# Routing of a mixture-of-experts layer tile by tile, inside the cross output projection

### Which function is being tuned?

```python
x = x + _cross_attn(_rmsnorm(x, g_cross), mem_k, mem_v, w_xq, w_xo)
x = x + _hmoe(_rmsnorm(x, g_ffn), w_grp, b_grp, w_exp, b_exp, w1, w3, w2)

def _hmoe(h, w_grp, b_grp, w_exp, b_exp, w1, w3, w2):
    ...
    glog = (x @ w_grp).astype(jnp.float32) + b_grp.astype(jnp.float32)
    gw, gsel = lax.top_k(jax.nn.softmax(glog, axis=-1), 1)
    ...
    eprob = jax.nn.softmax(elog[jnp.arange(n), gsel], axis=-1)
    ew, esel = lax.top_k(eprob, EXP_TOPK)
    gates = gw[:, None] * ew / jnp.sum(ew, axis=-1, keepdims=True)
    eid = gsel[:, None] * EXP_PER_GROUP + esel
    return _grouped_experts(x, eid, gates, w1, w3, w2).reshape(B, T, D)
    ...
        hmid = jax.nn.silu(xb @ w1[e]) * (xb @ w3[e])
        return hmid @ w2[e]
```

### What was edited?

The raw rows are turned in place of the normed ones; the norm's factor is applied to the logits by row, and its gain `g_ffn` to the router's weights and to the experts' turned input. Logits, choice, rank and table of a tile are worked out while the next tile's projection runs; the table no longer waits for the overflow's share, which is made after the first expert's up projection. The router's weights are loaded earlier, and so is the second expert's block for place 1. The router's small tiles lie over constants of earlier stages. At the start of the kernel the first weight block is loaded in two halves.

```diff
+                if tag == "mk":
+                    sp.dma_start(wslot[n % 2][:, 0:KC // 2, :], src[:, 0:KC // 2, :]).then_inc(w_first_in, 16)
+                    sp.dma_start(wslot[n % 2][:, KC // 2:, :], src[:, KC // 2:, :]).then_inc(w_in[n % 2], 16)
+                    return
                 sp.dma_start(wslot[n % 2], src).then_inc(w_in[n % 2], 16)
...
+            J.wait_filled(sp, "XOsT", 1, 1)
+            sp.dma_start(moe_place(1, 1), moe_chunk(1, 1)).then_inc(moe_in(1, 1), 16)
...
             J.wait_filled(sp, "logit", LAST_HALF[-1])
             sp.dma_start(moe_place(0, 1), moe_chunk(0, 1)).then_inc(moe_in(0, 1), 16)
-            sp.wait_ge(xg_in, 16)
-            sp.dma_start(moe_place(1, 1), moe_chunk(1, 1)).then_inc(moe_in(1, 1), 16)
...
             for n, i in enumerate(LAST_HALF):
+                x, y, row = xr[0:rows(i), i, :], slice(12 + n, 13 + n), hn[n % 2][0:rows(i), :]
                 if n >= 2:
-                    stored_and_turned(n - 2)
-                    J.wait_filled(act, "h3T", LAST_HALF[n - 2], 1)
                     act.wait_ge(rows_out[n % 2], 16 * (n // 2))
                 J.wait_emptied(act, "x2", 1, i)
-                norm_root(12 + n, xr[0:rows(i), i, :])
-            for n in range(3, 5):
-                stored_and_turned(n)
+                st.did(act.activation(row, x, ACT.Square, accum_out=ss[0:rows(i), y]))
+                turned("h3T", i)
+                st.settle(act)
+                act.activation(y0[0:rows(i), y], ss[0:rows(i), y], ACT.Abs_reciprocal_sqrt, scale=1.0 / D, bias=EPS)\
+                    .then_inc(rooted, 1)
+                act.wait_ge(scaled, n + 1)
+                st.did(act.activation(row, x, ACT.Copy, scale=nt[0:rows(i), 2, y]))
+                st.settle(act)
+                act.dma_start(tok_rows[P * i:P * i + rows(i), :], row).then_inc(rows_out[n % 2], 16)
...
+            for n, i in enumerate(LAST_HALF):
+                add_rows("x2", 1, i)
+                if n:
+                    rows_placed(n - 1)
+                turned("h3T", i)
+                row_scale(n)
+                experts_picked(n)
+                if n < NT:
+                    gate_inputs(n)
+            rows_placed(NT)
+            dve.wait_ge(tabled, 1)
+            dve.tensor_scalar(table[:, 0:NE // 2], psum[6][:, 0:NE // 2], float(NONE), None, ALU.add).then_inc(routed, 1)
...
+            def experts_picked(n):
                 i = LAST_HALF[n]
...
+                J.empties(dve.scalar_tensor_tensor(out=lg[0:r, :], in0=J.bank("logit", i)[0:r, 0:40],
+                                                   scalar=nt[0:r, 2, 12 + n:13 + n], in1=R["bias"][0:r, :],
+                                                   op0=ALU.mult, op1=ALU.add), "logit", i)
+                J.wait_emptied(dve, "logit", i)
+                v(dve.max(R["m8"][0:r, :], lg[0:r, 0:8]))
+                v(dve.max_index(i8[0:r, 0, :], R["m8"][0:r, :], lg[0:r, 0:8]))
...
+            for n, i in enumerate(LAST_HALF):
+                rows_of(("x2", 1, i), i, w, oT, {} if n == 0 else {0: lambda: ranked_and_turned(n - 1), 3: lambda: logit(n - 1),
+                                                                   5: lambda: placed_before(n - 1)})
+            ranked_and_turned(NT)
+            into_table(NT - 1)
+            logit(NT)
+            ranks(NT)
+            into_table(NT)
...
             rows_turned(0)
             up(0, 0)
+            overflow_table()
             up(0, 1)
             rows_turned(1)
+            pe.wait_ge(ov_routed, 1)
             down(0, 0)
```

More of the change, by code:

```diff
@@ L213, in plan_jobs, with first_half @@
     add("A", "Os", 1)
-    def summed(what, turn, samples):
+    def first_half(what, samples):
         for i, _ in TILES:
@@ L221, in summed @@
                     add("V", *name)
[L222 to L236, removed]
+    first_half("x1", [("OsT", 1)])
+    for n, i in enumerate(LAST_HALF):
+        add("V", "x1", 1, i)
+        if n >= 2:
+            turned("h2T", [(LAST_HALF[n - 2], 0)])
+    for n in (NT - 1, NT):
+        turned("h2T", [(LAST_HALF[n], 0)])
     for half in range(2):
@@ L263, in plan_jobs @@
     add("V", "XOs", 1, 1)
-    summed("x2", "h3T", [("XOsT", 1, 0), ("XOsT", 1, 1)])
-    add("V", "rank")
-    add("V", "table")
+    first_half("x2", [("XOsT", 1, 0), ("XOsT", 1, 1)])
+    add("V", "x2", 1, LAST_HALF[0])
+    for n, i in enumerate(LAST_HALF):
+        if n:
+            add("V", "rank", n - 1)
+        turned("h3T", [(i, 0)])
+        add("V", "logit", i)
+        if n < NT:
+            add("V", "x2", 1, LAST_HALF[n + 1])
+    add("V", "rank", NT)
     return jobs
@@ L1174, in rows_turned @@
                 act.wait_ge(xt_full, j + 1)
-                act.activation(xT[:, 4:8, :], psum[1].rearrange("p (k t) -> p k t", k=4), ACT.Copy).then_inc(xt_free, 1)
+                for k in range(4):
+                    ins = act.activation(xT[:, 4 + k, :], psum[1][:, P * k:P * (k + 1)], ACT.Copy, scale=gcol[:, 1, 4 + k:5 + k])
+                ins.then_inc(xt_free, 1)
             def gate_exp(j, c):
@@ L1600, in add_rows, with first_half @@
                 J.empties(ins, tag, half, i)
[L1602 to L1606, removed]
+            def first_half(what, meanwhile):
                 for i, _ in TILES:
@@ L1611, in summed, with norm @@
                         meanwhile()
[L1612 to L1627, removed]
+            def norm(n):
+                i = LAST_HALF[n]
+                norm_scale(7 + n, xr[0:rows(i), i, :], hn[(7 + n) % 2][0:rows(i), :])
             dve.wait_ge(xr_in, 32)
             dve.wait_ge(gain_in, 32)
-            summed("x1", "h2T", 7, lambda: out_turned(1))
+            first_half("x1", lambda: out_turned(1))
+            for n, i in enumerate(LAST_HALF):
+                add_rows("x1", 1, i)
+                if n:
+                    norm(n - 1)
+                if n >= 2:
+                    turned("h2T", LAST_HALF[n - 2])
+            norm(NT)
+            for n in (NT - 1, NT):
+                turned("h2T", LAST_HALF[n])
             for half in range(2):
@@ L1709, in _, with lists, row_scale @@
             mem_out(1)
-            lg = rt["lg"].rearrange("p (i n) -> p i n", n=36)
-            def logit(n):
+            R = rt
+            m = R["m"].rearrange("p (k i e) -> p k i e", k=2, i=5)
+            eid, rk = (R[name].rearrange("p (k i) -> p k i", k=2) for name in ("eid", "rk"))
+            ge = R["ge"].rearrange("p (i n) -> p i n", n=NG)
+            def lists(r, n):
+                return iota[0:r, 0:n].unsqueeze(1).to_broadcast([r, 2, n])
+            def row_scale(n):
+                r = rows(LAST_HALF[n])
+                y = slice(12 + n, 13 + n)
+                dve.wait_ge(rooted, 13 + n)
+                root, mean, tmp = y0[0:r, y], ss[0:r, y], [nt[0:r, k, y] for k in range(3)]
+                v(dve.scalar_tensor_tensor(out=tmp[0], in0=mean, scalar=D * EPS, in1=root, op0=ALU.add, op1=ALU.mult))
+                v(dve.scalar_tensor_tensor(out=tmp[1], in0=tmp[0], scalar=-0.5 / D, in1=root, op0=ALU.mult, op1=ALU.mult))
+                dve.scalar_tensor_tensor(out=tmp[2], in0=tmp[1], scalar=1.5, in1=root, op0=ALU.add, op1=ALU.mult)\
+                    .then_inc(scaled, 1)
@@ L1727, in _ @@
[L1727 to L1738, removed]
@@ L1748, in _ @@
-            for i in range(5):
-                ins = dve.tensor_tensor(pr[:, i], lg[:, i, NG:36].rearrange("p (g e) -> p g e", g=NG),
-                                        ohg[:, i, :].unsqueeze(2).to_broadcast([P, NG, EPG]), ALU.mult)
-            v(ins)
-            se = R["se"].rearrange("p (i n) -> p i n", n=8)
-            for i in range(5):
-                ins = dve.tensor_reduce(se[:, i, :], pr[:, i].rearrange("p g e -> p e g"), AX, ALU.add)
-            v(ins)
-            me = R["me"].rearrange("p (i n) -> p i n", n=8)
@@ L1768, in _ @@
-            eid = R["eid"].rearrange("p (k i) -> p k i", k=2)
-            for k in range(2):
-                ins = dve.scalar_tensor_tensor(out=eid[:, k, :], in0=gi, scalar=float(EPG), in1=ek[:, k, :],
-                                               op0=ALU.mult, op1=ALU.add)
-            v(ins)
-            m = R["m"].rearrange("p (k i n) -> p k i n", k=2, i=5)
-            ms = R["ms"].rearrange("p (i n) -> p i n", i=5)
-            for k in range(2):
-                ins = dve.tensor_tensor(m[:, k], iota3(NE), eid[:, k, :].unsqueeze(2).to_broadcast([P, 5, NE]), ALU.is_equal)
@@ new lines, in experts_picked @@
+                v(dve.tensor_reduce(R["se"][0:r, :], pr.rearrange("p g e -> p e g"), AX, ALU.add))
+                v(dve.max(R["me"][0:r, :], R["se"][0:r, :]))
+                v(dve.max_index(i8[0:r, 1, :], R["me"][0:r, :], R["se"][0:r, :]))
+                v(dve.tensor_copy(R["ek"][0:r, :], i8[0:r, 1, 0:2]))
+                v(dve.scalar_tensor_tensor(out=eid[0:r, :, i], in0=gi.to_broadcast([r, 2]), scalar=float(EPG),
```

(217 more changed lines are left out.)

163 lines of the change are left out of this document (70 added, 93 removed).

### What did one profiled run look like?

The page is one execution under the profiler, slowest core; times in us unless marked ns, Lnnn a source line. Parts: engine busy times, 40 slices in busy tenths (PEclk is TensorE's granted clock), DMA queues, the critical chain, the costliest instruction groups (busy, mean ns, idle before and its releaser), DMA issues.

```text
span 1740.4 us, 17601 instructions
## 1 busy us (share of the span) xinstructions
PE 1455.1 (84%) x6988; PEld 637.1 (37%) x6988; DVE 503.5 (29%) x931; ACT 270.7 (16%) x592; POOL 96.0 (6%) x106
## 2 busy tenths in 40 slices
PE   6999999888999889869878877887887788788781
PEld 3544554553444554523222322222232223223220
DVE  2055785454130431432121212112121211212124
ACT  3114244532020320200000000000000000000002
POOL 3100000000000000000000000000000000000002
PEclk9999999999899999879989989988998998899896
DMA  8931220469621256459999999999999999999975
GB/s 299 272 129 49 75 97 13 158 200 323 249 108 49 73 218 247 160 233 428 427 428 427 428 427 428 428 428 427 429 428 427 428 429 428 427 427 427 426 313 182
DMA packets 76054, 521.99 MB, mean 300 GB/s; under 512 B 8435, under 2 KB 8995, under 8 KB 51425
## 3 DMA queue, kind: packets, MB, share of 16 engines
q1 hardware_dynamic: 58112, 468.47, 65.3%
q0 software_dynamic: 14768, 45.98, 8.1%
q10 hardware_dynamic: 3120, 6.82, 1.1%
HBM read 496.98 MB, written 32.11 MB: 304 GB/s over the span
## 4 chain that ended last, share of the span: by engine, by line
PE 47%; DMA 40%; DVE 8%; ACT 2%; issue 2%; SPq 1%; POOL 0%; POOLq 0%; ACTq 0%; DVEq 0%
DMA ring<-w 39%; PE psum L2460 12%; PE psum L1950 10%; PE psum L1938 7%; PE psum L2040 3%; PE psum L2437 3%; PE psum L1923 1%; PE psum L2293 1%; PE psum L2316 1%; DVE ring L1388 1%; DMA ring<-w_in 1%; PE psum L2167 1%; PE psum L2200 1%; PE psum L2088 1%; PE psum L2304 1%
## 5 line engine op out<-in xcount | busy, mean ns | idle before, releaser
L2437 PE MATMUL psum<-ring,r_c 128*64 128x512 f32 x1536 | 370.9, 638 | 83.5 <-DMA ring<-w 82.6
L2460 PE MATMUL psum<-ring,r_c 128*64 128x512 f32 x1024 | 260.8, 662 | 89.0 <-DMA ring<-w 77.3
L2437 PEld LDWEIGHTS psum<-ring,r_c 128*64 128x64 f32 x1536 | 119.9, 147 | 331.1 <-issue 213.8
L1853 DVE TENSOR_SCALAR r_c<-r_c 128x512 f32<-128x512 f32 x32 | 13.7, 427 | 752.2 <-ACT r_c L1182 752.2
L2460 PEld LDWEIGHTS psum<-ring,r_c 128*64 128x64 f32 x1024 | 82.0, 151 | 245.7 <-issue 202.3
L1938 PE MATMUL psum<-r_h,ring 128*128 128x512 f32 x320 | 138.7, 594 | 0.0
L1950 PE MATMUL psum<-ring,r_h 128*128 128x512 f32 x256 | 115.7, 612 | 4.3 <-DMA ring<-w_in 4.3
L1855 DVE RECIPROCAL r_c<-r_c 128x512 f32<-128x512 f32 x32 | 107.3, 3353 | 1.1
L1182 ACT ACTIVATE r_c<-psum 128x512 f32<-128x512 f32 x32 | 19.1, 597 | 540.0 <-PE psum L2437 540.0
L1938 PEld LDWEIGHTS psum<-r_h,ring 128*128 128x128 f32 x320 | 60.4, 190 | 75.1 <-issue 75.1
L785 POOL DMA_INDIRECT out_rows<-r_c,maskd x32 | 31.7, 989 | 897.4 <-ACT r_c L1192 897.4
(11 more groups left out here) (350 smaller groups left out, 1298.5 us busy)
## 6 DMA issues: line engine op xcount, KB each, us to landing
ring<-w SPq DMA_DIRECT2D x160, 2048.0 KB, 22.6
r_h<-w SPq DMA_DIRECT2D x16, 2048.0 KB, 28.1
r_mix<-w SPq DMA_DIRECT2D x16, 2048.0 KB, 29.8
ring<-w_in SPq DMA_DIRECT2D x7, 2048.0 KB, 14.0
out_rows<-zeros POOLq DMA_DIRECT2D x3, 4096.0 KB, 22.0
ring<-cache_mem_v SPq DMA_DIRECT2D x8, 1024.0 KB, 9.0
ring<-cache_mem_k POOLq DMA_DIRECT2D x8, 1024.0 KB, 8.1
ring<-cache_moba_v SPq DMA_DIRECT2D x24, 256.0 KB, 6.0
```

Of the source, the lines that this page charges most:

```text
L2437: ins = pe.matmul(psum[2 + 2 * u + m][CAP * half:CAP * (half + 1), :], xT[:, k, CAP * u:CAP * (u + 1)], moe_place(2 * q + m, u)[:, kk, 512 ...
L2460: ins = pe.matmul(psum[7][CAP * half:CAP * (half + 1), :], heT[u][:, k % 4, CAP * (k // 4):CAP * (k // 4 + 1)], moe_place(4 + q, u)[:, kk, ...
```

### What were the times without the change?

| | before |
|---|---|
| time, median of 3 runs | 1743.39 us (1742.35 to 1748.91) |
| profiled execution | 1742.44 us, span 1740.4 us |
| TensorE busy | 1455.1 us (84%) |
| VectorE busy | 503.5 us (29%) |
| ScalarE busy | 270.7 us (16%) |
| chain that ended last, by engine | PE 47%, DMA 40%, DVE 8% |
| DMA | 521.99 MB, mean 300 GB/s |

### What was predicted before the run?

The prediction took the expert weight stream, from about 760 us, as the bound, so only its start counts. Routing 13 us earlier plus 2 us from the halved first block, 15 us in sum, gave 1728 us, range 1719 to 1736.

### Did it help?

Run time went down by 0.74%.

| | before | after |
|---|---|---|
| time, median | 1748.91 us (5 runs, 1742.35 to 1750.52) | 1733.39 us (5 runs, 1731.64 to 1736.46) |
| ratio | | 0.9926, interval 0.9901 to 0.9951 |
| measured again, in the last experiment | 1744.87 us (19 runs) | 1735.65 us (9 runs), ratio 0.9950, interval 0.9934 to 0.9966 |
| profiled execution | 1742.44 us, span 1740.4 | 1736.46 us, span 1734.4 |
| TensorE busy | 1455.1 us | 1462.4 us |

By these ratios the kernel is faster by 0.74% in the first measurement and 0.50% in the second, about 9 to 13 us; the medians alone differ by 15.5 us, with five runs on each side, and by 9.2. The profiled execution before was one of the quickest of its kind and the one after the slowest of its five, so the two spans differ by 6.0 us only.

A forecast was written before the change was run, and what follows sets the result against it.

The forecast's parts named there:

- The bound: Expert stage from about 760 us: a weight stream, DMA engines busy 0.99 at 421 GB/s; only when it starts counts.
- The predicted 13 us of routing: Between projection and experts: four of five tiles' routing hidden, so experts start near 744 to 745, 13 us earlier.
- The projection's growth: Second half of output projection: about 9 us more TensorE work from four logits, turned tiles, ranks and tables; ends near 726.5.
- What stays behind it until the gather may go: After the projection: one tile's chain of 9 us, but the row store releases the gather near 737.
- From the release to the first expert's matmul: Gather to experts: gather issue and flight 5.0 us, turning and copy 2.5; experts start near 744 to 745.
- The store, not the table: Gather's release: the last row store, about 5 us to issue and 5.4 to land, frees it near 737.
- The start: Kernel start: first matmul waits 14.02 us for a 2 MB block; halving it gives back about 2 us.
- The feared slowdown: Projection: VectorE operations outlast a 6.87 us tile, stalling TensorE 8 us in each of five; about 1755 us; slower given 0.04.

The follow-up runs named there:

- the last experiment: The changed kernel, unaltered, run again beside the kernel before and a variant with first block whole and next block held back: 1735.65 us, ratio 0.9950.

### Why the time fell in the range and the parts of the sum did not hold

**What decided the time.** The experts' matmuls start earlier, for two reasons that weigh about the same in the times. The first is that four of five tiles' routing now runs between projection matmuls. From the first projection matmul to the first expert's matmul the kernel before took 101.62 us, and the changed one 94.95, 94.79 and 94.50 in three traces (the last with the first weight block loaded whole, as before the change), 6.7 to 7.1 us less. The same tile-by-tile operations moved behind the projection made that stretch 118.72 us and the kernel 1758.14 us, 0.77% slower than before, so it is the hiding and not a smaller amount of work. In the time, the change without the other reason was 4.1 us faster than before (ratio 0.9976, 0.9962 to 0.9990). The other reason is the first weight block in two halves: put alone into the kernel before, it took 4.2 us off the time (0.9970, 0.9957 to 0.9984). The whole change came to a ratio of 0.9926 (0.9901 to 0.9951) at first and 0.9950 (0.9934 to 0.9966) when measured again.

**The bound was right.** The prediction held that the expert stage is a weight stream and only its start counts. From the first expert's matmul to the end took 982.1 to 984.9 us in eight traces, while that start ranged from 749.4 to 773.5. The weight block that the change loads earlier (at 663.41 us in place of 754.89) shows no gain inside the stage: a later load of the same stream was issued 127.1 us behind the first expert's matmul in both kernels (at 884.81 us before, 877.44 after, in one trace of each). With the routing behind the projection the experts started 23.1 us later than with the change and the time was 22.5 us longer (1758.14 us after 1735.65).

**The predicted 13 us of routing became 6.7 in the trace.** Three terms of the sum were too small.

- *The projection's growth*, predicted as 9 us: from its first to its last matmul it took 61.5 us before (656.12 to 717.63) and 72.6 after (655.44 to 728.0), so 11.1. The four hidden tiles' logits took 0.69 us for the tile of 32 rows and 1.71 for each of the others, 5.8 in place of four times 1.3.
- *What stays behind it until the gather may go*, predicted as 10.5 us (726.5 to 737): 13.9 (728.0 to 741.86). The table chain took 12.2 in place of 9 (to 740.23). The last tile's choice on VectorE took the 3.0 us predicted for it (733.38 to 736.40). But add, turning, copy and logits took 5.4 us in place of 4.1, with 2.53 for logits that took 1.71 between projection matmuls, and rank, placing and table 3.8 in place of 1.8, where TensorE had waited 3.2 us for the choice. Its granted clock was 0.67 on the mean from 728 to 740, and 1.00 while it worked on the projection. The store took 9.46 us from its issue in place of 5.4.
- *From the release to the first expert's matmul*, predicted as 7.5 us: 8.5, with 0.9 to the gather's start, 4.30 of flight, 1.97 of turning and 1.15 for four scaled copies on ScalarE. The kernel before had taken 7.9 for the same step (749.82 to 757.74), so this term was small from the start.

The three come to 2.1 + 3.4 + 1.0 = 6.5 us, the whole of what is missing.

**The store, not the table: right, but only just.** The prediction had the last row store release the gather, and it did, 1.6 us behind the table. Its landing was mis-sized because the median of four stores before, 5.4 us, stood for it, whereas in the new schedule one 2 MB weight load is started 4.4 us ahead of it and another 1.0 us behind it. In one execution with the second of these held back until the gather had landed, the store took 5.4 us, the table released the gather, and the middle stretch fell from 94.95 to 92.35 us. The Trainium skill, "DMA: Bandwidth & Descriptors", section "Issuing engines are not separate DMA queues", says that transfers started by different engines run on the same 16 DMA engines and interleave. The trace agrees: ScalarE's store of 512 KB took 9.5 us amid SyncE's loads, and 2.7 us in the median of its five stores, one of which is of 128 KB.

**The start was mis-sized the other way.** Predicted as 2 us; the first matmul came 3.5 us earlier (14.29 after 17.76), and the halves alone were worth 4.2 us of time. So two misses, 6.5 us too much for the routing and 2 too little for the start, partly cancelled. That the time lay inside the range of 1719 to 1736 us, at 1733.39 and at 1735.65 when measured again, was in part luck: the forecast of 1728 was 5 to 8 us too low.

**The feared slowdown** was that VectorE's small operations outlast a tile and stall TensorE. They did not: a full tile's choice took 3.3 us (703.06 to 706.3), and TensorE was busy for 38 of 38 us from 690 to 728.

**What stays open.** The change without the halves gained 4.1 us of time where its trace shows 7.1 in the middle stretch. The interval of the time, 1.7 to 6.6 us, leaves out the 7.1. Between its trace and that of the kernel before the execution is 4.7 us shorter: 7.1 less in the middle, and 2.2 more from the experts to the end (984.89 after 982.66). That last stretch was 984.0 to 984.9 in four traces with the change and 982.1 and 982.7 in two without it, but 982.5 and 982.8 in two further ones with it, so it isn't shown that the rest is lost there. For the halves it is the other way round: the time shows 4.2 us, but of the 3.5 us at the first matmul the five traces with them kept only 2.7, 1.4, 0.7, 0.1 and -1.0 us at the first projection matmul. How much each part is worth is therefore known to a few microseconds only.

### What carries over to other kernels?

In front of a stage that keeps the DMA engines busy throughout, as here at 0.98 of the time, what counts is the moment at which it may start: cut the trace there, and judge each part of a change by the stretch it lies in. Small dependent steps belong between the matmuls of another tile, where they also find TensorE at full clock; but what is hidden lengthens the stage that hides it, and the last tile's chain stays in full, so price that chain from single-tile durations at the clock it will see. And before starting a large prefetch early, look which small transfer on the path it will meet.

### What did the runs show of the hardware?

TensorE's clock made one execution differ from the next more than a microsecond-sized change does. In two traces with the first block whole, alike in all that runs before 730 us, the same 24 small matmuls followed the same wait of 1.49 us for VectorE near 145 us: 2.60 us in one, 4.79 in the other, where the granted clock was 0.54 on the mean from 146 to 152 us, between the levels of 2.4 and 1.2 GHz. From 180 to 200 us it was 0.91 in the slower one and 1.00 in the other, though TensorE was busy all the time in both. At 254 us the slower one was 5.3 us behind (the same matmuls began at 254.02 and 248.68), and at the first projection matmul 6.8 us.

Near 250 us, behind a wait of 2.12 us in both, the kernel before ran at full clock and the changed one, 3.8 us earlier in its course, at half. The changed kernel's stretch:

```profile
248.00:254.00 6.00, 6.00 (x35) 5.16 (x34) 0.89 (x4) 2.31 (x4) 0.00 (x0) 0.50 0.32 120
```

and that of the kernel before:

```profile
248.00:254.00 6.00, 5.41 (x48) 5.33 (x49) 2.17 (x6) 0.85 (x2) 0.00 (x0) 1.00 0.93 347
```

This took 3.1 us of the start's gain, and not in that execution alone: from 240 to 262 us the granted clock was 0.84 on the mean in all five traces with the halved block, and 1.00, 1.00 and 0.86 in the three with the block whole. The kernel before with nothing but the halves shows it too:

```profile
248.00:254.00 6.00, 6.00 (x38) 5.51 (x38) 0.90 (x4) 2.39 (x5) 0.00 (x0) 0.58 0.24 87
```

Even so its ten runs were 4.2 us faster in the median. A gain of a few microseconds early in a kernel with such waits is judged by many runs, and not by one trace.
